# Hybrid RG-LRU and pooling block on 8 cores: tile 1's squares from transposed x, and x1 transposed by DMA in phase 2

## Chip, cores and metric

The kernel runs on all 8 cores of one Trainium2 chip; each core has 2 of the 16 sequences, all with the same program and no traffic between cores. The time is that of the slowest core, in microseconds (us). A core has TensorE (PE in the rows; PEld is its weight load), VectorE (DVE), ScalarE (ACT), GpSimd (POOL) and SyncE (SP), each with its own instruction stream that is worked off in order, and 16 DMA engines that serve the transfers which SP, ScalarE and GpSimd issue.

## What is computed

The reference, cut to what matters here (one layer, x of 16 x 2048 x 1024, p of 256 per position):

```python
h = rmsnorm(x, norm_g)
xa, ga, xb, gb, ma, mb = split(h @ w_in)
ya = rg_lru(causal_conv4(xa)) * silu(ga)
yb = (pool(xb) - xb) @ w_pool * scale * silu(gb)
merged = sigmoid(ma) * (ya @ w_proj_lru) + sigmoid(mb) * (yb @ w_proj_pool)
x = x + merged @ w_out
gate = sigmoid(rmsnorm(x, ple_norm_g) @ w_ple_gate)
x = x + gate * (p @ w_ple_proj)
return rmsnorm(x, final_g)
```

The x after the first residual is called x1 below, and the x after the gate x2.

## The kernel before

Every engine's program is written out by hand, and so are its semaphores: what stands in a loop body in some order is worked off in that order, and a wait holds up all that stands behind it on its engine.

Phase 1 (about 0 to 848 us) works on tiles of T = 512 positions, NT = 8 of them in all, the two sequences in turn, with features on the partitions. For each tile j and each of 8 feature blocks there is one q = 8j + s, 64 in all. In a loop over q, TensorE forms the projections of h (`project`, L591), the two gate products of the RG-LRU (L626, L628) and, 11 q later, the merge products with weights wp that are loaded again for each block. ScalarE copies and applies functions (xs, bx, ba, thi, be, thg, at the end of its q xcb, which TensorE's next L626 needs). VectorE does the convolution (L895), the scan (L985) and in the last q of a tile the norm of the next (L884). The squares for the norm of a tile come from x by rows, loaded into xin or xalt and squared by ScalarE with an accumulator (`square_rows`, L718). Tile 0 is another case: its squares are taken from transposed x, added on VectorE and summed over partitions by TensorE with a matrix of ones (ring place "rb", 0). Tile 1's rows (four blocks of 512 KB) are loaded by `load_rows1`, squared by `square_rows1` in q = 1 to 3, turned to a rstd by GpSimd, spread over a diagonal by VectorE (L975) and multiplied by ones on TensorE ("rb", 1).

Phase 2 (848 us to the end) works on NU = 32 tiles of U = 128 positions, now with positions on the partitions. In step t, TensorE forms d0 and d1 (the halves of m @ w_out, L676) of tile t; then for tile t-2 g0, e0, g1, e1 (halves of the gate product, L689, 8 matmuls each, and of p @ w_pe, L696, 2 each); then it transposes x1n of tile t-1 in eight pieces (L705). The six products of a step fill the six banks of PSUM in turn (`ring2`). VectorE adds the residual (L1034), does the gate block of tile t-2 (L1043 and L1046, twice), multiplies x1 of tile t by its rstd and the norm vector g2b into x1n (L1052) and x2 of tile t-2 into y (L1059). ScalarE does the two tanh of tile t-2 (L846), the copy of the transposed x1n out of PSUM (L853), the square of x1 of tile t (L858) and the square of x2 of tile t-2 (L865). GpSimd turns each sum of squares into a rstd with two small instructions (`rstd`, L463 and L466) and loads pT. SP loads x rows and m and stores y; a row buffer xr is taken by a new x load when the store of y out of it has landed, and there are five.

The weights w_out, w_pg and w_pe of phase 2 are cast to bfloat16 by DMAs through HBM during phase 1, and loaded by SP at q = 67 to 69, between the loads of wp.

Of the kernel before, what the change touches and what calls it, by code (L numbers as in the profile page):

```python
# [9 lines left out]
ALU = mybir.AluOpType  # L10
# [83 lines left out]
def build_program():  # L94
# [16 lines left out]
    g2_d = dt("ple_norm_g", [D], F32, kind="ExternalInput").ap()  # L111
# [5 lines left out]
    scr_wpg = dt("scr_wpg", [128, 8, D], BF16).ap()  # L117
    scr_wpe = dt("scr_wpe", [128, 2, D], BF16).ap()

    with ExitStack() as st:  # L120
# [3 lines left out]
        cst = sb("cst", [128, 120], F32)  # L124
        ident = sb("ident", [128, 128], BF16)
# [5 lines left out]
        x23 = hT[2][:].rearrange("p k t -> p (k t)").bitcast(F32).rearrange("p (b t) -> p b t", b=2)  # L131
        x1 = w_m[:, 8:16].rearrange("p b k n -> p (b k n)").bitcast(F32).rearrange("p (k t) -> p k t", k=8)
        x0 = sb("x0", [128, 8, T], F32)
        ya = [x0[:, 4 * i:4 * i + 4, :].bitcast(BF16).rearrange("p a (b t) -> p (a b) t", b=2) for i in range(2)]
        yb = [sb("yb%d" % i, [128, 4, T], BF16) for i in range(2)]
# [35 lines left out]
        with ExitStack() as s2:  # L171
# [9 lines left out]
            g2b = sb2("g2b", [128, D], F32)  # L181
            fg = sb2("fg", [128, D], F32)
            xr += [sb2("xr%d" % i, [128, D], F32) for i in (2, 3)]

            xr.append(sb2("xr4", [128, D], F32))
            mI += [sb2("mI%d" % i, [128, 8, 256], BF16) for i in (1, 2)]
            th = [sb2("th%d" % i, [128, 512], F32) for i in range(2)]
            x1n = [sb2("x1n%d" % i, [128, D], BF16) for i in range(3)]
            junk = sb2("junk", [128, D], BF16)
            x1nT = [sb2("x1nT%d" % i, [128, 8, U], BF16) for i in range(3)]  # L190
            pT = [sb2("pT%d" % i, [128, 2, U], BF16) for i in range(3)]
            bank2 = [ps2("qs%d" % i, [128, 512], F32) for i in range(NB2)]
            tp = [ps2("tp%d" % i, [128, 8, U], BF16) for i in range(2)]
# [912 lines left out]
```

## Time and profile before

| | us |
|---|---|
| median of 3 runs (lowest, highest) | 1134.02 (1133.58, 1134.55) |
| the profiled execution, its time | 1133.56 |
| its span on the slowest core, core 0 | 1132.0 |
| spans of the eight cores | 1120.9 to 1132.0 |

| engine | busy us | share of the span |
|---|---|---|
| TensorE matmuls | 1038.2 | 92% |
| VectorE | 883.2 | 78% |
| ScalarE | 704.6 | 62% |
| GpSimd | 377.5 | 33% |

The profile is of the slowest core in one execution. A timeline row gives the start, the time from the first start to the last end, the engine, the line and the tiles, and in brackets how long the engine was idle before it and who released it. Register, branch and semaphore instructions don't count as busy. TensorE's matmuls overlap: one of 512 columns has a duration of 0.38 us in the rows, and the next starts 0.216 us after it.

### The profile page before, as it was taken

What the parts mean: (1) busy time and instruction counts of PE and PEld (TensorE: products, weight loads), DVE (VectorE), ACT (ScalarE), POOL (GpSimd) and SP (SyncE); (2) the same over time, 40 slices, a digit from 0 to 9 for tenths busy, and PEclk for the clock granted to TensorE, in tenths of its full rate; (3) what the DMA queues carried; (4) which work ended last, traced back from release to release, by engine and by line L of the source; (5) the groups of instructions that cost most, each with busy time, mean ns of one, the idle gap of its engine ahead of it and who ended that gap; (6) DMA issues with size and microseconds to landing.
All of it is one profiled execution on the core that took longest, in us unless ns stands there. A gap on an engine that the chain in (4) does not pass through costs nothing.

```text
span 1132.0 us, 19199 instructions; the slowest of 8 cores (1120.9 to 1132.0 us)
## 1 busy us (share of the span) xinstructions
PE 1038.2 (92%) x4900; PEld 471.5 (42%) x4900; DVE 883.2 (78%) x1175; ACT 704.6 (62%) x1128; POOL 377.5 (33%) x656
## 2 busy tenths in 40 slices
PE   3746889999999899999999999999989999999993
PEld 0312333444444344444444444444434444444441
DVE  4659978989888788998888898778335777777774
ACT  3957866667777676776777767675214455555553
POOL 3524644323523332352333332232002333333331
PEclk9878998999999999999999999999999999999997
DMA  8965897436335533432542321112763555555541
GB/s 161 220 136 100 104 180 156 96 74 155 91 69 121 122 74 93 128 98 57 132 139 60 90 66 57 38 43 60 237 191 107 160 157 173 177 173 160 175 125 72
DMA packets 69516, 136.71 MB, mean 121 GB/s; under 512 B 7696, under 2 KB 29328, under 8 KB 69136
## 3 DMA queue, kind: packets, MB, share of 16 engines
q1 hardware_dynamic: 52096, 112.74, 33.3%
q0 software_dynamic: 15440, 21.11, 13.6%
q10 hardware_dynamic: 1872, 1.62, 0.8%
q8 instruction: 43, 0.70, 0.3%
q14 instruction: 65, 0.53, 0.2%
HBM read 128.23 MB, written 33.04 MB: 142 GB/s over the span
## 4 chain that ended last, share of the span: by engine, by line
PE 66%; DVE 12%; issue 8%; DMA 7%; ACT 4%; POOL 1%; DVEq 1%; SPq 0%; ACTq 0%; POOLq 0%
PE ps L591 45%; PE qs L676 8%; PE qs L689 7%; DMA xin<-x 5%; DVE bx L895 4%; DVE hT L884 3%; PE qs L696 2%; DMA wp<-scr_wp 1%; PE ps L628 1%; PE tp L705 1%; DVE th L1043 1%; PE ps L626 1%; ACT bx L778 1%; DMA x<-xT 1%; DVE bx L901 1%
## 5 line engine op out<-in xcount | busy, mean ns | idle before, releaser
L591 PE MATMUL ps<-hT,w_f_sb 128*128 128x512 bf16 x1528 | 369.6, 387 | 14.4 <-DVE hT L884 14.4
L895 DVE SCALAR_TENSOR_TENSOR bx<-xs,cst,bx 128x512 f32<-128x512 f32 x192 | 192.8, 1004 | 85.7 <-ACT bx L778 71.1
L591 PEld LDWEIGHTS ps<-hT,w_f_sb 128*128 128x128 bf16 x1528 | 151.7, 100 | 202.5 <-issue 31.1
L591 PE MATMUL ps<-hT,w_m_sb 128*128 128x512 bf16 x1024 | 232.2, 380 | 0.2 <-DVE sgb L959 0.2
L591 PEld LDWEIGHTS ps<-hT,w_m_sb 128*128 128x128 bf16 x1024 | 100.3, 98 | 122.0 <-issue 2.7
L591 PE MATMUL ps<-x,wp 128*128 128x512 bf16 x512 | 120.9, 379 | 3.3 <-DMA wp<-scr_wp 3.3
L689 PE MATMUL qs<-w_pg_sb,x1nT 128*128 128x512 bf16 x512 | 120.9, 379 | 2.6 <-ACT x1nT L853 2.6
L676 PE MATMUL qs<-w_out_sb,mI 128*128 128x512 bf16 x512 | 115.5, 379 | 0.3
L775 ACT ACTIVATE xs<-ps 128x512 f32<-128x512 f32 x64 | 37.9, 593 | 94.3 <-PE ps L591 88.4
L985 DVE TENSOR_TENSOR_SCAN be<-ba,carry,bx 128x512 f32<-128x512 f32 x64 | 84.2, 1315 | 14.4 <-DVE bx L901 14.4
L463 POOL TENSOR_SCALAR stat<-stat 128x1 f32<-128x1 f32 (+1 forms) x71 | 36.4, 513 | 173.3 <-ACT x1n L858 139.7
L547 POOL TENSOR_SCALAR be<-be 128x512 f32<-128x512 f32 x64 | 54.6, 853 | 118.9 <-ACT be L810 118.9
L846 ACT ACTIVATE th<-qs 128x512 f32<-128x512 f32 x64 | 38.1, 597 | 86.2 <-PE qs L689 86.2
L517 POOL COPY halo_a<-xs 128x3 f32<-128x3 f32 x64 | 16.3, 255 | 208.2 <-ACT xs L775 208.1
L942 DVE SCALAR_TENSOR_TENSOR tha<-tha,ps 128x512 f32<-128x512 f32 x64 | 43.7, 683 | 44.7 <-PE ps L591 44.2
L591 PEld LDWEIGHTS ps<-x,wp 128*128 128x128 bf16 x512 | 50.0, 98 | 63.9 <-issue 3.7
L689 PEld LDWEIGHTS qs<-w_pg_sb,x1nT 128*128 128x128 bf16 x512 | 49.9, 98 | 62.9 <-issue 2.9
L676 PEld LDWEIGHTS qs<-w_out_sb,mI 128*128 128x128 bf16 x512 | 48.7, 98 | 54.0 <-issue 0.9
L1052 DVE SCALAR_TENSOR_TENSOR x1n<-xr,stat,g2b 128x1024 bf16<-128x1024 f32 x32 | 41.1, 1285 | 31.6 <-POOL stat L466 31.6
L591 PE MATMUL ps<-yb,wp 128*128 128x512 bf16 x256 | 65.7, 379 | 0.0
L1059 DVE SCALAR_TENSOR_TENSOR xr<-xr,stat,fg 128x1024 f32<-128x1024 f32 x32 | 41.1, 1284 | 30.8 <-POOL stat L466 30.8
L815 ACT ACTIVATE tha<-ps 128x512 f32<-128x512 f32 x64 | 38.8, 606 | 41.8 <-PE ps L591 25.8
(114 smaller groups left out, 1671.6 us busy)
## 6 DMA issues: line engine op xcount, KB each, us to landing
wp<-scr_wp SPq DMA_DIRECT2D x56, 384.0 KB, 4.4
xr<-x SPq DMA_DIRECT2D x32, 512.0 KB, 3.6
y<-xr SPq DMA_DIRECT2D x32, 512.0 KB, 2.7
xT<-xT SPq DMA_DIRECT2D x48, 256.0 KB, 4.4
xin<-x SPq DMA_DIRECT2D x23, 512.0 KB, 5.9
m_scr<-mT SPq DMA_DIRECT2D x64, 128.0 KB, 2.2
mI<-m_scr SPq DMA_DIRECT2D x16, 512.0 KB, 4.5
w_f_sb<-w_in POOLq DMA_DIRECT2D x24, 256.0 KB, 19.8
```

What stands on the lines that cost most here:

```text
L547: e.tensor_scalar(out=be[r % 3][:], in0=be[r % 3][:], scalar1=1.0, scalar2=0.0, op0=ALU.min, op1=ALU.max).then_inc(p_cl, 1)
L591: ins = e.matmul(bank[:], lhsT=w[:, k, :], rhs=src[:, k, :], start=(k == 0), stop=(k == nk - 1))
L676: ins = e.matmul(bank[:], lhsT=mI[j % 3][:, k, (t % 2) * U:(t % 2) * U + U], rhs=w_out[:, k, h * 512:(h + 1) * 512], start=(k == 0), stop= ...
L689: ins = e.matmul(bank[:], lhsT=x1nT[b][:, k, :], rhs=w_pg[:, k, h * 512:(h + 1) * 512], start=(k == 0), stop=(k == 7))
L775: e.activation(out=xs[q % 2][:, 3:T + 3], in_=bank[:], func=AF.Copy).then_inc(a_xs, 1)
L815: e.activation(out=tha[:], in_=bank[:], func=AF.Tanh, scale=0.5).then_inc(a_tm, 1)
L846: e.activation(out=th[h][:], in_=bank[:], func=AF.Tanh, scale=0.5).then_inc(a_th, 1)
L895: e.scalar_tensor_tensor(out=y[:], in0=xs[q % 2][:, i:i + T], scalar=col(CW + i * 8 + q % 8), in1=y[:], op0=ALU.mult, op1=ALU.add).then_in ...
L942: e.scalar_tensor_tensor(out=tha[:], in0=tha[:], scalar=1.0, in1=bank[:], op0=ALU.add, op1=ALU.mult).then_inc(v_ma, 1)
L985: e.tensor_tensor_scan(out=be[p % 3][:], data0=ba[p % 3][:], data1=bx[p % 4][:], initial=carry[:, seq, sp:sp + 1], op0=ALU.mult, op1=ALU.a ...
L1052: e.scalar_tensor_tensor(out=x1n[t % 3][:], in0=xr[t % 5][:], scalar=stat2[:, 1, t:t + 1], in1=g2b[:], op0=ALU.mult, op1=ALU.mult).then_in ...
L1059: e.scalar_tensor_tensor(out=xr[i % 5][:], in0=xr[i % 5][:], scalar=stat2[:, 3, i:i + 1], in1=fg[:], op0=ALU.mult, op1=ALU.mult).then_inc( ...
```

## The change

**Tile 1's squares.** `load_rows1` and `square_rows1` go. SP loads the transposed x1 of tile 1 earlier (q = 0 to 2 in place of 1 to 4), ScalarE squares its eight blocks, VectorE adds them with the table SUMS, TensorE sums over partitions, and ScalarE makes the rstd with Ln and Exp, as for tile 0. The first row loads of tile 2 stand at q = 3 and not 4. TensorE's first product of each tile waits for the norm's pieces one by one.

**Phase 2.** x1 is no longer multiplied by the rstd and by the norm vector ahead of the gate product. ScalarE copies it to bfloat16 (x1b), SP transposes it by DMA from SBUF to SBUF (x1T), the norm vector is multiplied into w_pg when it is cast on ScalarE (q = 67 to 74, in pieces that SP loads as float32), and the rstd, with the factor 0.5 of the tanh, is the scale of the tanh. There are six row buffers, and y is made three steps after the residual in place of two.

The diff, cut to its core:

```diff
@@ SP
+                def transpose_x1(t):
+                    e.wait_ge(a_x1, 2 * t + 2)
+                    if t >= 1:
+                        e.wait_ge(d_t[(t - 1) % 3], 16 * ((t - 1) // 3 + 1))
+                    if t >= 3:
+                        u = use2["g1", t - 3]
+                        e.wait_ge(full2[u % NB2], u // NB2 + 1)
+                    e.dma_start_transpose(out=x1T[t % 3][:], in_=x1b[t % 3][:]).then_inc(d_t[t % 3], 16)
...
-                    if q in (1, 2, 3, 4):
-                        load_x1(2 * q - 2)
-                        load_x1(2 * q - 1)
-                    if 4 <= q < 8:
-                        load_rows(q - 4)
+                        for k in {0: (0, 1), 1: (2, 3, 4), 2: (5, 6, 7)}.get(q, ()):
+                            load_x1(k)
+                    if 3 <= q < 7:
+                        load_rows(q - 3)
...
-                        e.dma_start(out=w_pg[:], in_=scr_wpg).then_inc(d_wpg, 16)
...
+                    if q > NQ + GLAG and q - NQ - GLAG + 1 < 8:
+                        load_pg(q - NQ - GLAG + 1)
...
@@ GpSimd
-                for t in range(NU + 2):
+                for t in range(NU + 3):
                     if t < NU:
-                        rstd(stat2[:, 0, t:t + 1], stat2[:, 1, t:t + 1], a_s2, t + 1, p_r2, t, 1)
-                    if t >= 2:
-                        rstd(stat2[:, 2, t - 2:t - 1], stat2[:, 3, t - 2:t - 1], a_s3, t - 1, p_r3, t - 2, 1)
...
+                        rstd(stat2[:, 0, t:t + 1], stat2[:, 1, t:t + 1], a_s2, t + 1, p_r2, t, 1, 4.0)
+                    if t >= 3:
+                        rstd(stat2[:, 2, t - 3:t - 2], stat2[:, 3, t - 3:t - 2], a_s3, t - 2, p_r3, t - 3, 1)
...
@@ TensorE
-                    if 1 <= t <= NU:
-                        i = t - 1
-                        e.wait_ge(v_n2, i + 1)
-                        if i >= 2:
-                            e.wait_ge(a_t2, i - 1)
-                        for k in range(8):
-                            ins = e.transpose(tp[i % 2][:, k, :], x1n[i % 3][:, k * 128:(k + 1) * 128], ident[:])
-                        ins.then_inc(pe_t2, 1)
...
@@ ScalarE
                 for t in range(NU + 2):
+                    if t < NU:
+                        if t >= 3:
+                            e.wait_ge(d_t[t % 3], 16 * (t // 3))
                         for h in range(2):
+                            hs = slice(h * 512, (h + 1) * 512)
+                            e.wait_ge(v_x1, 2 * t + h + 1)
+                            e.activation(out=x1b[t % 3][:, hs], in_=xr[t % 6][:, hs], func=AF.Copy).then_inc(a_x1, 1)
...
+                        if h == 0 and t < NU:
+                            square_x1(t)
```

In VectorE's loop the line of y moves from the end of the step to the place right behind the residual, for tile t-3. Two places in the order show it.

GpSimd, one step in the middle of phase 2 (a_s2 counts ScalarE's squares of x1, a_s3 those of x2), before:

```order
L463 TENSOR_SCALAR stat<-stat 128x1 [waits a_s2]
L466 TENSOR_TENSOR stat<-stat,cst 128x1 [waits p_r2]
L463 TENSOR_SCALAR stat<-stat 128x1 [waits a_s3]
L466 TENSOR_TENSOR stat<-stat,cst 128x1 [waits p_r3]
L569 DMA pT<-pT 128x256 [waits qs_full3]
```

The order is the same after the change (lines 468, 471 and 568), but the second pair now belongs to tile t-3 where it belonged to t-2.

VectorE, one step in the middle of phase 2, before (p_r2 and p_r3 are GpSimd's rstd of x1 and of x2):

```order
L1034 SCALAR_TENSOR_TENSOR xr<-qs,xr 128x512 [waits d_xr0,qs_full4]
L1034 SCALAR_TENSOR_TENSOR xr<-qs,xr 128x512 [waits qs_full5]
L1043 SCALAR_TENSOR_TENSOR th<-th,qs 128x512 [waits qs_full1,a_th]
L1046 SCALAR_TENSOR_TENSOR xr<-th,xr 128x512 [waits v_th]
L1043 SCALAR_TENSOR_TENSOR th<-th,qs 128x512 [waits qs_full3,a_th]
L1046 SCALAR_TENSOR_TENSOR xr<-th,xr 128x512 [waits v_th]
L1052 SCALAR_TENSOR_TENSOR x1n<-xr,stat,g2b 128x1024 [waits p_r2]
L1059 SCALAR_TENSOR_TENSOR xr<-xr,stat,fg 128x1024 [waits p_r3]
```

and with the change:

```order
L1021 SCALAR_TENSOR_TENSOR xr<-qs,xr 128x512 [waits d_xr0,qs_full4]
L1021 SCALAR_TENSOR_TENSOR xr<-qs,xr 128x512 [waits qs_full5]
L1028 SCALAR_TENSOR_TENSOR xr<-xr,stat,fg 128x1024 [waits p_r3]
L1037 SCALAR_TENSOR_TENSOR th<-th,qs 128x512 [waits qs_full1,a_th]
L1042 SCALAR_TENSOR_TENSOR xr<-th,xr 128x512 [waits v_th,a_s2,a_x1]
L1037 SCALAR_TENSOR_TENSOR th<-th,qs 128x512 [waits qs_full3,a_th]
L1042 SCALAR_TENSOR_TENSOR xr<-th,xr 128x512 [waits v_th,a_s2,a_x1]
```

The product with the rstd and g2b is gone, and y stands between the residual and the gate block.

ScalarE, one step in the middle of phase 2 with the change (v_x1 and v_x2 are VectorE's residual and gate block, d_t the DMA transposes):

```order
L838 ACTIVATE x1b<-xr 128x512 [waits d_t1,v_x1]
L838 ACTIVATE x1b<-xr 128x512 [waits v_x1]
L847 ACTIVATE th<-qs,stat 128x512 [waits p_r2,qs_full0,v_x2]
L718 ACTIVATE junk,stat<-xr 128x1024 [waits a_s2]
L847 ACTIVATE th<-qs,stat 128x512 [waits qs_full2,v_x2]
L855 ACTIVATE junk,stat<-xr 128x1024 [waits v_x2,a_s3]
```

Before, a step was two tanh, the copy out of PSUM, the square of x1 and the square of x2, in that order; now the copies of x1 stand first and the square of x1 between the two tanh.

## Rows read from the trace of the kernel before

**Rows 1.** Busy time by stretches (us, count), TensorE's granted clock, DMA share, GB/s.

```profile
60.00:90.00 30.00, 13.83 (x52) 5.67 (x51) 16.10 (x23) 16.08 (x26) 8.56 (x15) 0.72 0.63 128
...
780.00:840.00 60.00, 56.73 (x263) 25.59 (x262) 25.39 (x37) 13.78 (x23) 0.37 (x2) 1.00 0.69 213
...
1000.00:1050.00 50.00, 50.00 (x269) 24.14 (x268) 38.34 (x49) 27.02 (x44) 17.70 (x31) 1.00 0.52 168
```

**Rows 2.** Timelines of SP, ScalarE and TensorE at the start.

```profile
55.94 0.54 SPq L301 DMA_DIRECT2D xin<-x  x1
...
72.90 1.06 ACT L718 ACTIVATE xin<-xin 128x1024 f32<-128x1024 f32 x1 [12.46 <-DMA xin<-x]
...
83.69 0.58 PE L626 MATMUL ps<-xcb,w_a_sb 128*128 128x512 bf16 x1 [16.17 <-ACT xcb L833]
```

**Rows 3.** Timeline of a step of phase 2, TensorE.

```profile
1004.10 0.61 PE L705 MATMUL tp<-ident,x1n 128*128 128x128 bf16 x8
...
1004.55 3.62 PE L676 MATMUL qs<-w_out_sb,mI 128*128 128x512 bf16 x16
...
1012.32 0.61 PE L705 MATMUL tp<-ident,x1n 128*128 128x128 bf16 x8
```

**Rows 4.** The same timeline, ScalarE and VectorE.

```profile
999.59 1.06 ACT L865 ACTIVATE junk<-xr 128x1024 bf16<-128x1024 f32 x1 [0.89 <-DVE xr L1046]
...
1000.56 0.19 ACT L865 ACTIVATION_READ_ACCUMULATOR junk<-xr 128x1 f32 x1
...
1001.83 0.60 ACT L846 ACTIVATE th<-qs 128x512 f32<-128x512 f32 x1 [1.08 <-PE qs L689]
...
1002.47 1.28 DVE L1059 SCALAR_TENSOR_TENSOR xr<-xr,stat,fg 128x1024 f32<-128x1024 f32 x1 [0.86 <-POOL stat L466]
...
1003.67 1.28 DVE L1034 SCALAR_TENSOR_TENSOR xr<-qs,xr 128x512 f32<-128x512 f32 x2
...
1004.87 0.68 DVE L1043 SCALAR_TENSOR_TENSOR th<-th,qs 128x512 f32<-128x512 f32 x1
...
1007.04 0.69 DVE L1046 SCALAR_TENSOR_TENSOR xr<-th,xr 128x512 f32<-128x512 f32 x1
...
1007.88 1.06 ACT L865 ACTIVATE junk<-xr 128x1024 bf16<-128x1024 f32 x1 [0.96 <-DVE xr L1046]
...
1015.32 0.71 DVE L1046 SCALAR_TENSOR_TENSOR xr<-th,xr 128x512 f32<-128x512 f32 x1
```

**Rows 5.** Timeline of ScalarE, a copy from float32 to bfloat16 and what follows.

```profile
41.83 0.62 ACT L833 ACTIVATE xcb<-bx 128x512 bf16<-128x512 f32 x1
42.35 1.04 ACT L731 ACTIVATE xT<-xT 128x1024 f32<-128x1024 f32 x1
```

**Rows 6.** Timeline at the end: a rstd with no other engine busy.

```profile
1121.58 0.19 ACT L865 ACTIVATION_READ_ACCUMULATOR junk<-xr 128x1 f32 x1
1121.93 0.19 POOL L463 TENSOR_SCALAR stat<-stat 128x1 f32<-128x1 f32 x1 [5.64 <-ACT junk L865]
1122.27 0.55 POOL L466 TENSOR_TENSOR stat<-stat,cst 128x1 f32<-128x1 f32 x1
1122.93 1.28 DVE L1059 SCALAR_TENSOR_TENSOR xr<-xr,stat,fg 128x1024 f32<-128x1024 f32 x1 [2.46 <-POOL stat L466]
```

**Rows 7.** Timeline at the entry of phase 2, TensorE.

```profile
847.88 7.07 PE L676 MATMUL qs<-w_out_sb,mI 128*128 128x512 bf16 x32
...
860.05 1.89 PE L689 MATMUL qs<-w_pg_sb,x1nT 128*128 128x512 bf16 x8
```

**Rows 8.** DMA issues in 1000 to 1100 us: count, KB each, median us to landing.

```profile
y<-xr SPq DMA_DIRECT2D x12, 512.0 KB, 2.7
```

**Rows 9.** Timeline of ScalarE in q = 5, a table load.

```profile
78.17 1.28 ACT L790 ACT_TABLE_LOAD   x1
```

**Rows 10.** Waits of TensorE over the span: total, times, longest.

```profile
PE ps L591 <- DVE hT L884: 14.4, 5, 9.1
...
PE ps L591 <- DMA wp<-scr_wp: 3.3, 1, 3.3
```

More of the change, by code:

```diff
@@ L134, in build_program @@
         ya = [x0[:, 4 * i:4 * i + 4, :].bitcast(BF16).rearrange("p a (b t) -> p (a b) t", b=2) for i in range(2)]
+        sq1 = [sq4[:, k, :] for k in range(4)] + [x0[:, k, :] for k in range(4, 8)]
         yb = [sb("yb%d" % i, [128, 4, T], BF16) for i in range(2)]
@@ L780, in _ @@
                     if q == 5:
[L781 to L783 removed]
+                        spread_rms(1)
                     r = q - 1
@@ L833, in _ @@
                         e.activation(out=xcb[q % 2][:], in_=bx[q % 4][:], func=AF.Copy).then_inc(a_xcb, 1)
-                    for b in {1: (0,), 2: (1,), 3: (2, 3)}.get(q, ()):
-                        square_rows1(b)
+                    if NQ + GLAG <= q < NQ + GLAG + 8:
+                        k = q - NQ - GLAG
+                        if k == 0:
+                            filled1(e, "ga", NQ - 1)
+                        e.wait_ge(d_st[k % 2], 16 * (k // 2 + 1))
+                        e.activation(out=w_pg[:, k, :], in_=stage[k % 2][:], func=AF.Copy, scale=col(G2 + k)).then_inc(a_wpg, 1)
+                    for k in {1: (0, 1), 2: (2, 3, 4), 3: (5, 6, 7)}.get(q, ()):
+                        e.wait_ge(d_xc[k], 32)
+                        if k == 4:
+                            e.wait_ge(v_h, 8)
+                        e.activation(out=sq1[k], in_=x1[:, k, :], func=AF.Square).then_inc(a_s1, 1)
                 e.wait_ge(v_m, NQ)
@@ L839, in _ @@
                 for t in range(NU + 2):
-                    if t >= 2:
-                        i = t - 2
+                    if t < NU:
+                        if t >= 3:
+                            e.wait_ge(d_t[t % 3], 16 * (t // 3))
                         for h in range(2):
+                            hs = slice(h * 512, (h + 1) * 512)
+                            e.wait_ge(v_x1, 2 * t + h + 1)
+                            e.activation(out=x1b[t % 3][:, hs], in_=xr[t % 6][:, hs], func=AF.Copy).then_inc(a_x1, 1)
+                    for h in range(2):
+                        if t >= 2:
+                            i = t - 2
+                            if h == 0:
+                                e.wait_ge(p_r2, 2 * i + 2)
                             bank = filled2(e, "g%d" % h, i)
@@ L971, in _ @@
                         norm(*c)
-                    if q == 4:
-                        e.wait_ge(p_s1, 2)
-                        for b in range(4):
-                            e.tensor_scalar(out=thb[:, b * 128:(b + 1) * 128], in0=tha[:, 0:128],
-                                            scalar1=stat1[:, 1, 1, b:b + 1], scalar2=None, op0=ALU.mult).then_inc(v_s0, 1)
+                    for a, b, n in SUMS.get(q, ()):
+                        e.wait_ge(a_s1, max(a, b) + 1)
+                        if n:
+                            e.wait_ge(v_s1, n)
+                        e.tensor_tensor(out=sq1[a], in0=sq1[a], in1=sq1[b], op=ALU.add).then_inc(v_s1, 1)
                     if 0 <= p < NQ:
@@ L1026, in _ @@
                                                    op0=ALU.mult, op1=ALU.subtract).then_inc(v_df, 1)
-                for t in range(NU + 2):
+                for t in range(NU + 3):
                     if t < NU:
-                        a = t % 5
-                        e.wait_ge(d_xr[a], 16 * (t // 5 + 1))
+                        a = t % 6
+                        e.wait_ge(d_xr[a], 16 * (t // 6 + 1))
                         for h in range(2):
@@ L1087 @@
         "w_ple_gate": chunks(first["w_ple_gate"]), "w_ple_proj": chunks(first["w_ple_proj"]),
-        "ple_norm_g": first["ple_norm_g"], "final_g": f32(inputs["final_g"]),
+        "final_g": f32(inputs["final_g"]),
     }
```

245 lines of the change are left out of this document (100 added, 145 removed).

## Prediction, before the changed kernel was run

> **What bounds the kernel now.** I read the table by stretches first, then the list of waits of TensorE, then two timelines: the start on ScalarE and SP, and one steady step of phase 2 on all engines. In the third stretch of 30 us TensorE is busy for 13.8 of them; in the middle of phase 2 for 50.0 of 50 [rows 1]. So there are two places to look at.
>
> At the start ScalarE stands still for 12.5 us until the rows of tile 2 are in xin (L718), a load that SP issued only at 55.94 us, 17.0 before ScalarE could start; TensorE then waits 16.2 us for xcb, which stands behind it on ScalarE [rows 2].
>
> In phase 2 TensorE repeats itself every 8.22 us: the eight transposes start at 1004.10 and again at 1012.32, and from their start to the W_out product behind them it is 0.45 us [rows 3]. The other 36 matmuls of a step take 8.22 - 0.45 = 7.77, 0.216 each. So phase 2 is TensorE's. But a second loop is as long. VectorE ends the gate block of one tile at 1007.73 and of the next at 1016.03, 8.30 us later [rows 4]: ScalarE squares x2, GpSimd makes the rstd, VectorE writes y, adds the residual of the next tile (L1034), and does the next gate block. Whoever takes work from TensorE here gets only what this loop lets go. That is the point of the case.
>
> **The change, phase 2.** TensorE loses 0.45 us in each of 32 steps, 14.4 us, if nothing else becomes late. VectorE loses the x1n multiplication and ScalarE the copy out of tp, but ScalarE gets two copies of 128x512. The order of three programs changes, and this is where I choose.
>
> ScalarE, in iteration t: two copies of x1(t), which wait for VectorE's residual of the same t; tanh of half 0 of tile t-2; square of x1(t); tanh of half 1; square of x2(t-2). GpSimd: rstd of x1(t), and only then rstd of x2(t-3). VectorE: residual of t, then y(t-3), which waits for that second rstd, then the gate block of t-2, then the residual of t+1. So y(t-3), whose own square is long done, stands on GpSimd behind an rstd that waits for ScalarE's square of x1(t), and that waits for what VectorE did just before. The gate block, and with it the next residual, is queued behind y. The loop from one gate block's end to the next, by rows of before:
>
> - end of the block to ScalarE's start, 0.15 (1007.73 to 1007.88) [rows 4]
> - square of x2, 1.06 [rows 4]. VectorE's residual runs beside it and isn't in the sum
> - two copies of x1, 0.52 each by the distance of a copy of that form to the next instruction (41.83 to 42.35) [rows 5]: 1.04. Then a tanh, 0.60 of which the last 0.10 overlap as with the copy [rows 4, 5]: 0.50
> - square of x1 with its accumulator read, 1.16 (a square of that size, 999.59 to 1000.75) [rows 4]
> - rstd of x1, from the accumulator's end to the next engine's start: 1.16 where VectorE is idle (1121.77 to 1122.93) [rows 6], 1.72 where it is busy (1000.75 to 1002.47) [rows 4]. VectorE is idle in this wait, so I take 1.16
> - rstd of x2 right behind it: a gap of 0.15, then 0.34 and 0.55 [rows 6]: 1.04; by the busy case 0.56 more
> - y until the next instruction, 1.20 (1002.47 to 1003.67), and the gate block, 2.86 (1004.87 to 1007.73) [rows 4]
>
> Sum 0.15 + 1.06 + 1.04 + 0.50 + 1.16 + 1.16 + 1.04 + 1.20 + 2.86 = **10.17 us**, and 11.3 with two busy rstds. That is 2.4 us over TensorE's 7.77, so the new period is 10.17: +1.95 us a step. The same kind of sum for the order of before (0.15 + 1.16 + 1.72 + 1.20 for y + 1.20 for the residual + 2.86 = 8.29) gives the 8.30 that the rows show, which is why I trust it. The loop turns in full 29 times; the last turns have no x1 and are about as before. 29 x 1.95 = 56.6. At the entry, the first gate product starts after three W_out products, 48 matmuls or 10.35 us, where it came after 12.17 (847.88 to 860.05) [rows 7]: -1.8. Phase 2: **+55** (+47 with a period of 9.9, +87 with 11.3).
>
> The DMA transposes themselves I cost at nothing. No row shows one. The nearest row of phase 2 is the store of y, 2.7 us for 512 KB, twice their bytes [rows 8]; far off, the 17.0 us of xin in the crowded start would be 8.5 for half the bytes [rows 2]. They are chained, each waits for the one before, and one is issued a step, after the copies. So one may take the whole period of 10 us, and its gate product comes two steps later. From 2.7 to 8.5 the sum doesn't change; I take 3. Behind its wait on SP are queued the store of y(t-3), which VectorE gives later anyway, and the x load of tile t+3, which has over a step to spare; the sixth row buffer pays for the later y. The DMA engines are busy 0.52 of this stretch [rows 1].
>
> The Trainium skill, "VectorE: DVE Perf Modes", section "The three transpose paths", gives 1309 ns for a 128x128 bf16 transpose by DMA. If eight of these cost eight times that, one would take 10.5 us and the chain would be the period (a rival below). "DMA: Bandwidth & Descriptors", section "Latency and other measured facts", gives 261 GB/s as the effective rate, by which 256 KB would move in 1.0 us and nothing would change. No run so far shows which.
>
> **The change, start and phase 1.** Tile 1's 2 MB of rows are no longer read. ScalarE squares the transposed x1 instead: 8 squares of 128x512, by the 0.52 of a copy of that size 4.2 us, for 4 of 128x1024, 4.6 by the 1.16 above. VectorE adds seven times in place of four small multiplications; it is busy for 16.1 of 30 us in this stretch, which covers that [rows 1]; without cover it would be some 3 us. The load of tile 2's rows stands one q earlier on SP, issued at about 46 and not at 55.94, and 2 MB less stand ahead of it. Even with 12 us it lands when ScalarE asks, at 60.4, so the 12.5 us go. Given back: an Ln with a table load of its own and an Exp in q = 5 in place of one copy, 1.3 for the table [rows 9] and one more instruction of 128x512, together 2. Some more may be lost to the adds. Net **-9** (-12.5 to 0).
>
> At each tile's first product TensorE now waits piece by piece. It waited 14.4 us in five places, 9.1 of them once [rows 10], where VectorE is late and stays so. One wait gives back at most seven matmuls, 1.5 us. **-3** (-6 to 0). Once the weight load wp is late by 3.3 us [rows 10], behind 2 MB of w_pg on SP; w_pg now comes in eight pieces over eight steps, as float32. **-2** (-3.3 to 0). Its eight casts lie on ScalarE in a stretch where it is busy for 13.8 of 60 us [rows 1].
>
> **Sum.** The profiled execution has a span of 1132.0 and took 1133.56 us; the median of the runs is 1134.02. 1133.6 + 55 - 9 - 3 - 2 = 1174.6; I say 1175. Ends of the terms: 1133.6 + 47 - 22 = 1159, and 1133.6 + 87 = 1221.
>
> **Rivals.**
>
> *The transposes set the period* (0.12). The chain decides from 10.2 us each. For it: they move in small pieces, beside DMA engines that are busy half of the time. Against: plain DMAs of twice the bytes take 2.7. At 12 us plus the issue of 0.3 the period is 12.3, and the time 1175 + 29 x 2.1 = 1236. The skill's 1309 ns, taken eight times, would give 1175 + 29 x 0.6 = 1192.
>
> *TensorE's clock falls* (0.06). With a period of 10.17 TensorE is idle 2.4 us in each. At the lower of the two levels, 1.2 GHz, its 36 matmuls would take 15.5 us, and the time would be 1175 + 29 x 5.3 = 1330. Rows show both: the wait of 3.3 us for wp lies in a stretch with a granted clock of 1.00, and the stretch with the wait of 16.2 us has 0.72 [rows 1, 2, 10]. Gaps like the first are what I expect.
>
> *The time falls, because the loop has 2 us of slack that I don't see* (0.08). Place: y(t-3) on VectorE finds its rstd ready. It decides at a period of 8.22; at 7.77 it gives all: 32 x 0.45 + 1.8 = 16 less, with the start 1133.6 - 16 - 14 = 1104. Against it: even with the second rstd at no cost the loop is 9.1.
>
> *Phase 2 loses only what the start gains*, within 0.2%, at a period of 8.8 (0.02).
>
> The forecast has 0.72. With 0.12 and 0.06 that makes slower 0.90; less than 0.2% a measurement of this kernel can't tell from no change. The range runs from the low end of the forecast to the slow transposes at 12 us: 1158 to 1236 leaves out the fast case, the low clock and a tail.
>
> **What would show it.** In the profile of the changed kernel: a period of 10.0 to 10.6 in phase 2; VectorE idle about 5 us before y (L1028), released by GpSimd (L471); GpSimd's L468 waiting for the square of x1 (L718); TensorE idle 2 to 3 us in each step, its matmuls still 0.216 apart; ScalarE's wait of 12.5 us gone. It is wrong if VectorE doesn't wait before L1028 (the fast case), if TensorE waits for a DMA before the gate product at L682 (slow transposes), or if its matmuls stand 0.43 apart (the clock).

## The result, and the profile after

The changed kernel takes 1187.07 us, the median of 4 runs (1181.59 to 1189.78). The kernel before, run beside it, takes 1134.06 (1133.58 to 1134.55, 4 runs): a ratio of 1.0461 (95% interval 1.0424 to 1.0499). It is slower by 53 us. Its profiled execution took 1181.59 us with a span of 1179.7, so it is the fastest of the four; all that follows is read from it, and it lies 5.5 us under the median. In some executions, whatever the kernel, the cores of one die show a lower granted clock and take some per cent longer; the ratios and their intervals leave these out and a few medians below contain them, so where both are given the ratio counts.

First the page of the profile: busy time, the chain of work that ended last by engine, and two of the groups.

```profile
## 1 busy us (share of the span) xinstructions
PE 1049.7 (89%) x4644; PEld 458.5 (39%) x4644; DVE 845.4 (72%) x1145; ACT 717.0 (61%) x1170; POOL 344.7 (29%) x644
...
PE 53%; issue 15%; DVE 14%; ACT 8%; POOL 4%; DMA 4%; DVEq 1%; ACTq 0%; SPq 0%; POOLq 0%
...
L1028 DVE SCALAR_TENSOR_TENSOR xr<-xr,stat,fg 128x1024 f32<-128x1024 f32 x32 | 41.1, 1284 | 149.6 <-POOL stat L471 149.6
...
L468 POOL TENSOR_SCALAR stat<-stat 128x1 f32<-128x1 f32 (+1 forms) x70 | 13.4, 192 | 263.2 <-ACT junk L718 242.5
```

Then the waits of TensorE in phase 2, 900 to 1100 us (total, times, longest):

```profile
PE qs L689 <- DVE th L1037: 34.4, 19, 2.4
PE qs L669 <- DVE xr L1021: 3.2, 14, 0.6
```

VectorE stands idle for 149.6 us ahead of its 32 scalings of y, all of it released by GpSimd's rstd, and GpSimd stands for 242.5 us waiting for ScalarE's square of x1. TensorE waits about 1.8 us in each of 19 steps for a PSUM bank that the gate block has to empty. No wait of TensorE for a transpose is in the list. The stretches that answer to [rows 1]:

```profile
60.00:90.00 30.00, 24.99 (x96) 10.09 (x95) 28.52 (x41) 26.70 (x43) 13.40 (x23) 0.87 0.45 90
780.00:840.00 60.00, 57.86 (x268) 25.87 (x266) 21.27 (x31) 22.55 (x32) 2.50 (x5) 1.00 0.76 233
1000.00:1050.00 50.00, 38.44 (x173) 16.14 (x172) 23.39 (x32) 20.78 (x39) 10.23 (x25) 1.00 0.59 157
```

At the start TensorE is now busy for 25.0 of 30 us where it was 13.8; in phase 2 for 38.4 of 50 where it was 50.0. The span falls into two parts at each core's first product with W_out (L676 before, L669 after). Over the eight cores of the profiled executions, phase 1 ended at 836.8 to 847.9 us before, 842.0 in the mean, and at 825.8 to 831.6 now, 829.0 in the mean: **-13.0**. What is left of the span was 283.6 to 284.3, mean 283.9, and is 346.8 to 348.8, mean 347.6: **+63.7**. Between the slowest cores the two make 47.7 (1132.0 to 1179.7), 3.0 less than between the means.

One step of phase 2, the timeline of core 1, in the order of the loop that the prediction adds up. ScalarE, GpSimd and VectorE answer to [rows 4], TensorE to [rows 3]:

```profile
1004.85 1.28 DVE L1028 SCALAR_TENSOR_TENSOR xr<-xr,stat,fg 128x1024 f32<-128x1024 f32 x1 [4.89 <-POOL stat L471]
1006.05 0.68 DVE L1037 SCALAR_TENSOR_TENSOR th<-th,qs 128x512 f32<-128x512 f32 x1
...
1006.98 0.69 DVE L1042 SCALAR_TENSOR_TENSOR xr<-th,xr 128x512 f32<-128x512 f32 x1 [0.24 <-DVE th L1037]
1006.99 0.59 PE L689 MATMUL qs<-w_pe_sb,pT 128*128 128x512 bf16 x2 [2.14 <-DVE th L1037]
...
1008.51 0.69 DVE L1042 SCALAR_TENSOR_TENSOR xr<-th,xr 128x512 f32<-128x512 f32 x1 [0.24 <-DVE th L1037]
...
1009.35 1.06 ACT L855 ACTIVATE junk<-xr 128x1024 bf16<-128x1024 f32 x1 [6.06 <-DVE xr L1042]
...
1009.95 3.61 PE L669 MATMUL qs<-w_out_sb,mI 128*128 128x512 bf16 x16 [0.21 <-DVE xr L1021]
...
1010.40 1.13 ACT L838 ACTIVATE x1b<-xr 128x512 bf16<-128x512 f32 x2
1011.44 0.67 ACT L847 ACTIVATE th<-qs,stat 128x512 f32<-128x512 f32 x1
1012.01 1.04 ACT L718 ACTIVATE junk<-xr 128x1024 bf16<-128x1024 f32 x1
1012.96 0.19 ACT L718 ACTIVATION_READ_ACCUMULATOR junk<-xr 128x1 f32 x1
...
1013.32 0.18 POOL L468 TENSOR_SCALAR stat<-stat 128x1 f32<-128x1 f32 x1 [8.02 <-ACT junk L718]
...
1014.29 0.19 POOL L468 TENSOR_SCALAR stat<-stat 128x1 f32<-128x1 f32 x1
...
1015.29 1.28 DVE L1028 SCALAR_TENSOR_TENSOR xr<-xr,stat,fg 128x1024 f32<-128x1024 f32 x1 [4.89 <-POOL stat L471]
```

From y to y it is 10.44 us. The links: y 1.20 (1004.85 to 1006.05), gate block 3.15 (to 1009.20), 0.15, square of x2 1.05, two copies 1.04, tanh 0.57, square of x1 1.14 (1012.01 to 1013.15), both rstds 2.14 (to 1015.29). They add up to 10.44, each starting where the one before ends: a closed loop through VectorE, ScalarE and GpSimd, with TensorE outside it. The matmuls themselves are as fast as before (16 from 1009.95 on in 3.61).

The DMA issues of 1000 to 1100 us (count, KB each, median us to landing), which answer to [rows 8]:

```profile
y<-xr SPq DMA_DIRECT2D x9, 512.0 KB, 2.9
...
x1T<-x1b SPq DMA_TRANSPOSE x10, 3.3
```

A transpose of 256 KB has landed 3.3 us after its issue. In SP's timeline, the issue itself:

```profile
1001.28 1.22 SPq L353 DMA_TRANSPOSE x1T<-x1b  x1
```

It takes 1.22 us of SP. At the start [rows 2, 9] the load of xin goes out at 49.94 us, not 55.94. ScalarE's timeline there, from the square of these rows to the end of the norm of tile 1:

```profile
64.60 1.04 ACT L703 ACTIVATE xin<-xin 128x1024 f32<-128x1024 f32 x1
...
69.46 1.28 ACT L711 ACT_TABLE_LOAD   x1
70.76 0.69 ACT L711 ACTIVATE rbc<-ps,cst 128x512 f32<-128x512 f32 x1
71.54 0.63 ACT L713 ACTIVATE rbc<-rbc 128x512 f32<-128x512 f32 x1
72.19 1.28 ACT L773 ACT_TABLE_LOAD   x1
```

The square that waited 12.46 us does not wait. Of the two table loads around Ln and Exp only the one at L711 is new: the kernel before has 66 loads in all (32, 32, 1 and 1 by line), the changed one 67. The waits of TensorE over the span that answer to [rows 2, 10]:

```profile
PE ps L621 <- ACT xcb L816: 17.4, 7, 6.3
...
PE ps L592 <- DVE hT L873: 7.0, 3, 6.2
```

The longest wait for xcb, 16.2 us, has become 6.3, the 14.4 us in five waits for hT are 7.0 in three, and the wait for wp is gone.

### The profile page after: what moved, and what is told of

Read it like the earlier page. It is cut to its first block, busy times and chain, and to the rows that moved or that the text cites. A ratio compares the mean times of both kernels' runs of the same rounds, so it can differ in the third digit from the quotient of the medians.

```text
span 1179.7 us, 18944 instructions; the slowest of 8 cores (1172.6 to 1179.7 us)
## 1 busy us (share of the span) xinstructions
PE 1049.7 (89%) x4644; PEld 458.5 (39%) x4644; DVE 845.4 (72%) x1145; ACT 717.0 (61%) x1170; POOL 344.7 (29%) x644
## 4 chain that ended last, share of the span: by engine, by line
PE 53%; issue 15%; DVE 14%; ACT 8%; POOL 4%; DMA 4%; DVEq 1%; ACTq 0%; SPq 0%; POOLq 0%
PE ps L592 49%; DVE th L1037 4%; DVE bx L884 3%; POOL stat L471 3%; ACT junk L718 3%; DVE hT L873 2%; DVE xr L1021 2%; ACT th L847 1%; DMA xin<-x 1%; ACT x1b L838 1%; DMA w_m_sb<-xT 1%; POOL stat L468 1%; PE ps L623 1%; PE ps L621 1%; DVE bx L890 1%
## 5 line engine op out<-in xcount | busy, mean ns | idle before, releaser
L592 PE MATMUL ps<-hT,w_f_sb 128*128 128x512 bf16 x1536 | 377.2, 390 | 10.1 <-DVE hT L873 7.0
L1028 DVE SCALAR_TENSOR_TENSOR xr<-xr,stat,fg 128x1024 f32<-128x1024 f32 x32 | 41.1, 1284 | 149.6 <-POOL stat L471 149.6
L855 ACT ACTIVATE junk<-xr 128x1024 bf16<-128x1024 f32 x32 | 33.8, 1057 | 186.7 <-DVE xr L1042 186.7
L682 PE MATMUL qs<-w_pg_sb,x1T 128*128 128x512 bf16 x512 | 132.5, 406 | 0.0
L669 PE MATMUL qs<-w_out_sb,mI 128*128 128x512 bf16 x512 | 116.4, 381 | 7.2 <-DVE xr L1021 4.0
L972 DVE TENSOR_TENSOR_SCAN be<-ba,carry,bx 128x512 f32<-128x512 f32 x64 | 83.8, 1309 | 15.1 <-DVE bx L890 15.1
L468 POOL TENSOR_SCALAR stat<-stat 128x1 f32<-128x1 f32 (+1 forms) x70 | 13.4, 192 | 263.2 <-ACT junk L718 242.5
L689 PE MATMUL qs<-w_pe_sb,pT 128*128 128x512 bf16 x128 | 41.2, 405 | 50.5 <-DVE th L1037 50.5
L682 PEld LDWEIGHTS qs<-w_pg_sb,x1T 128*128 128x128 bf16 x512 | 52.6, 103 | 68.3 <-issue 14.1
L669 PEld LDWEIGHTS qs<-w_out_sb,mI 128*128 128x128 bf16 x512 | 49.1, 98 | 74.3 <-issue 20.3
L800 ACT ACTIVATE thb<-ps 128x512 f32<-128x512 f32 x64 | 38.6, 602 | 34.4 <-PE ps L592 34.4
```

The costliest lines, as they stand in the source:

```text
L592: ins = e.matmul(bank[:], lhsT=w[:, k, :], rhs=src[:, k, :], start=(k == 0), stop=(k == nk - 1))
L669: ins = e.matmul(bank[:], lhsT=mI[j % 3][:, k, (t % 2) * U:(t % 2) * U + U], rhs=w_out[:, k, h * 512:(h + 1) * 512], start=(k == 0), stop= ...
L682: ins = e.matmul(bank[:], lhsT=x1T[b][:, k, :], rhs=w_pg[:, k, h * 512:(h + 1) * 512], start=(k == 0), stop=(k == 7))
L689: ins = e.matmul(bank[:], lhsT=pT[b][:, k, :], rhs=w_pe[:, k, h * 512:(h + 1) * 512], start=(k == 0), stop=(k == 1))
L800: e.activation(out=thb[:], in_=bank[:], func=AF.Tanh, scale=0.5).then_inc(a_tm, 1)
L972: e.tensor_tensor_scan(out=be[p % 3][:], data0=ba[p % 3][:], data1=bx[p % 4][:], initial=carry[:, seq, sp:sp + 1], op0=ALU.mult, op1=ALU.a ...
```

## The experiments

My theory: the closed loop sets 10.44 us, and it exists only because y(t-3) stands, on GpSimd and on VectorE, behind x1(t). The rivals: the transposes, or a slower clock, set the period. The first four kernels cut the loop at single places or do one part of the change alone. Each group of kernels ran beside the kernel before on its own chip (medians there 1138.0, 1135.8 and 1132.5), so it is the ratios that compare across groups.

**GpSimd's order.** The rstd of the old tile's x2 ahead of that of the new tile's x1.

```diff
+                    if t >= 3:
+                        rstd(stat2[:, 2, t - 3:t - 2], stat2[:, 3, t - 3:t - 2], a_s3, t - 2, p_r3, t - 3, 1)
                     if t < NU:
                         rstd(stat2[:, 0, t:t + 1], stat2[:, 1, t:t + 1], a_s2, t + 1, p_r2, t, 1, 4.0)
-                    if t >= 3:
-                        rstd(stat2[:, 2, t - 3:t - 2], stat2[:, 3, t - 3:t - 2], a_s3, t - 2, p_r3, t - 3, 1)
```

> The changed kernel with one edit: in GpSimd's loop of phase 2 the rstd of x2(t-3) stands ahead of the rstd of x1(t). Theory (the loop over GpSimd's order sets the period of 10.44 us): y finds its rstd ready, VectorE's wait before L1028 goes from 4.9 us to under 0.3, the period falls to TensorE's own 36 x 0.216 = 7.77, and the time to about 1187 - 30 x 2.67 = 1107 (1100 to 1113). Rival (the DMA transposes set the period): their landing of 3.3 us isn't touched, so the period stays at 10.4 and the time at 1187. Rival (too much work on ScalarE or VectorE): a period between, 9 to 10 us, 1140 to 1170.

1110.09 us, ratio 0.9768 (0.9731 to 0.9805): faster than the kernel before, by two lines that change places. The timeline of its core 1, ScalarE's square of x2 in two steps, and y:

```profile
1000.10 1.06 ACT L855 ACTIVATE junk<-xr 128x1024 bf16<-128x1024 f32 x1 [1.87 <-DVE xr L1042]
...
1002.42 1.28 DVE L1028 SCALAR_TENSOR_TENSOR xr<-xr,stat,fg 128x1024 f32<-128x1024 f32 x1 [0.35 <-POOL stat L471]
...
1007.87 1.06 ACT L855 ACTIVATE junk<-xr 128x1024 bf16<-128x1024 f32 x1 [1.88 <-DVE xr L1042]
```

Its stretch from 1000 to 1050 us, with the columns of [rows 1]:

```profile
1000.00:1050.00 50.00, 50.00 (x233) 22.70 (x232) 34.23 (x45) 30.78 (x53) 15.28 (x32) 1.00 0.85 212
```

The period is 7.77 us, exactly the 36 matmuls of [rows 3]; VectorE waits 0.35 before y and not 4.89; TensorE is busy for 50.0 of 50. What is left of the span behind the first W_out product is 267.6 to 271.5 us over the cores, mean 269.1, where it was 283.9 before and 347.6 in the changed kernel. TensorE's 14.4 us of transposes are now really gained. The same DMA transposes are in it. TensorE's granted clock in this stretch is 1.00. So the loss of the changed kernel is this order, and neither rival.

**VectorE's order.** y(t-3) behind the gate block of the turn instead of ahead of it.

```diff
...
-                        e.wait_ge(p_r3, 2 * i + 2)
-                        e.scalar_tensor_tensor(out=xr[i % 6][:], in0=xr[i % 6][:], scalar=stat2[:, 3, i:i + 1], in1=fg[:],
-                                               op0=ALU.mult, op1=ALU.mult).then_inc(v_y, 1)
                     if 2 <= t <= NU + 1:
...
                                                    op1=ALU.add).then_inc(v_x2, 1)
+                    if t >= 3:
...
+                        e.wait_ge(p_r3, 2 * i + 2)
+                        e.scalar_tensor_tensor(out=xr[i % 6][:], in0=xr[i % 6][:], scalar=stat2[:, 3, i:i + 1], in1=fg[:],
+                                               op0=ALU.mult, op1=ALU.mult).then_inc(v_y, 1)
```

> The changed kernel with one edit: on VectorE y(t-3) stands behind the gate block of t-2 instead of ahead of it; GpSimd's order is that of the changed kernel. Theory: the same loop is opened at another link, because the gate block no longer waits for the rstd. By the durations in the trace a period of 7.77 (residual, copies, tanh, square, two rstds and y come to about 7.5), time 1100 to 1115. Rival (GpSimd's order is slow for a reason of its own, not through what waits behind y): still 10 us and 1187. Rival (transposes): 1187.

1109.57 us, ratio 0.9771 (0.9728 to 0.9815). TensorE is busy for 49.6 of 50 us, and what is left of the span behind the first W_out product is 266.6 us in the mean. GpSimd still waits for the square of x1, 119.6 us in 24 times between 900 and 1100, but almost nobody waits for GpSimd now (VectorE once, 1.3 us). The loop is cut by either edit; one is enough.

**Two waits less.** The last addition of the gate block waits in the changed kernel also for the two readers of x1.

```diff
                             e.wait_ge(v_th, 2 * i + h + 1)
-                            e.wait_ge(a_s2, i + 1)
-                            e.wait_ge(a_x1, 2 * i + 2)
```

> The changed kernel without VectorE's two extra waits before the second instruction of the gate block (for the square of x1 and for the copies, both long done, and implied by the wait for the tanh ahead of it). In the trace that instruction starts 0.24 us after its predecessor's end, with one wait it was 0.10. If the extra waits cost this, the period falls by 2 x 0.14 = 0.28 to 10.16, which is the period that was forecast, and the time by 29 x 0.28 = 8, to 1179. If the 0.24 us have another cause, nothing changes.

1179.22 us, ratio 1.0378 (1.0337 to 1.0419). The timeline, y, the gate block's first half and the next y:

```profile
998.29 1.28 DVE L1028 SCALAR_TENSOR_TENSOR xr<-xr,stat,fg 128x1024 f32<-128x1024 f32 x1 [4.89 <-POOL stat L471]
999.50 0.68 DVE L1037 SCALAR_TENSOR_TENSOR th<-th,qs 128x512 f32<-128x512 f32 x1
1000.28 0.69 DVE L1040 SCALAR_TENSOR_TENSOR xr<-th,xr 128x512 f32<-128x512 f32 x1
...
1008.46 1.28 DVE L1028 SCALAR_TENSOR_TENSOR xr<-xr,stat,fg 128x1024 f32<-128x1024 f32 x1 [4.89 <-POOL stat L471]
```

Period 10.17. The addition starts 0.10 us after the multiplication's end, as in the kernel before, and not 0.24. Both semaphores have long been at their values in the changed kernel, so two waits that wait for nothing cost 0.14 us at each half, and the period is 0.27 longer by them. What is left of the span is 339.8 us in the mean, 7.8 less than in the changed kernel.

**The start alone**, on the kernel before: tile 1's squares from the transposed x1, the earlier load of xin, the waits piece by piece. The core of the edit:

```diff
-                    for b in {1: (0,), 2: (1,), 3: (2, 3)}.get(q, ()):
-                        square_rows1(b)
+                    for k in {1: (0, 1), 2: (2, 3, 4), 3: (5, 6, 7)}.get(q, ()):
+                        e.wait_ge(d_xc[k], 32)
...
+                        e.activation(out=sq1[k], in_=x1[:, k, :], func=AF.Square).then_inc(a_s1, 1)
```

> The kernel before with the change's part in phase 1 alone: tile 1's squares from transposed x, rows of tile 2 loaded one q earlier, TensorE's piecewise waits at each tile's first product; phase 2 and its weights as before. Theory: phase 2 starts at about 848 - 12 = 836 us, and keeps its length, so the time is 1134 - 12 = 1122 (1117 to 1127); the wait for xin of 12.5 us is gone, the late weight load wp of 3.3 us stays. If w_pg's new loading and not the head gave most of the earlier start of phase 2 (the first W_out product came at 831 in place of 848), the gain is under 5 us.

1131.34 us, ratio 0.9936 (0.9908 to 0.9965): 7.3 us gained (4 to 10), not 12. Phase 1 ends at 836.2 in the mean of the cores, 5.8 sooner. Part of the stall stayed; the list of waits of core 1:

```profile
PE ps L608 <- ACT xcb L807: 20.1, 9, 6.5
...
ACT xin L700 <- DMA xin<-x: 14.4, 5, 6.0
```

ScalarE still waits 6.0 us at one of these loads, and TensorE still 20.1 in all for xcb, where it was 31.2 in eight times before (core 0). Over the eight cores, ScalarE's longest wait for rows in xin was 9.2 to 12.5 us before and is 3.5 to 6.0 here: the 12.5 of [rows 2] was that of the slowest core alone.

**All but the start.** The changed kernel with the start of the kernel before (the edit above the other way round).

> The change without its part for the start: phase 2, the gate weights with the norm vector and the six row buffers as in the changed kernel, tile 1's squares from the rows as before. The start alone gave -7.3 us, so if the parts add up this takes 7 us more than the changed kernel: 1194 (1188 to 1200), ratio 1.048 to 1.058, with the first product with W_out on the slowest core some 8 us later than in the changed kernel and the period 10.4. If the parts do not add up (phase 2 waits anyway for what the start delays), it equals the changed kernel, 1187.

1189.98 us, ratio 1.049 (1.0428 to 1.0551). Phase 1 ends at 832.7 in the mean, 9.3 us sooner than in the kernel before; the rest takes 348.4. The loss of phase 2 (+64.5) is thus there without the start as well. With the 5.8 of the start alone the 9.3 make 15.1, against 13.0 measured with both. But this measure moves from kernel to kernel: the three that leave the changed kernel's phase 1 as it is (GpSimd's order, VectorE's order, two waits less) end it at 834.9, 831.7 and 834.3 in the mean, up to 5.9 later than the 829.0 of the changed kernel. So it is not shown whether the start or the other edits are worth more in phase 1. Nor did I take the other edits apart, such as the casts that GpSimd no longer issues or the w_pg that no longer passes through DRAM.

**Each transpose twice, three times, in a chain.** Each repetition writes the same result again, and SP waits for each before it issues the next. The core of the edit:

```diff
-                    e.dma_start_transpose(out=x1T[t % 3][:], in_=x1b[t % 3][:]).then_inc(d_t[t % 3], 16)
+                    for r in range(2):
+                        if r >= 1:
+                            e.wait_ge(d_t[t % 3], 32 * (t // 3) + 16 * r)
+                        e.dma_start_transpose(out=x1T[t % 3][:], in_=x1b[t % 3][:]).then_inc(d_t[t % 3], 16)
```

> The changed kernel with each DMA transpose of phase 2 done twice, the second issued when the first has landed; the result is the same. One transpose lands 3.3 us after its issue in the trace of the changed kernel, so a tile's two take about 6.8 to 7.5 us of a period of 10.44, and SyncE waits some 3.5 us more in a step. My theory (the loop over the two squares and GpSimd's order sets the period, the transposes are hidden): period 10.4 to 10.6, time 1180 to 1195, ratio 1.04 to 1.055. The rival, that the transposes or what they move set the period: one takes then about 10 us of its queue per tile, and two would give a period of 14 us or more and a time above 1280.

1198.25 us, ratio 1.054 (1.0484 to 1.0595): 3 us above the times that I had expected, at the end of the ratios. The cores differ. On cores 0 to 3 y comes every 10.47 to 10.56 us in the mean from 900 to 1060, where the changed kernel has 10.46 to 10.49, and on core 2 four steps from 943.89 to 985.67 are 10.44 or 10.45 each. On cores 4 to 7 it is 10.87 to 11.20, and on core 7, the slowest, y comes at 952.00 and 1042.82 eight turns later, 11.35 us each: above the 10.4 to 10.6 of my expectation. TensorE waits for x1T on both, 11.0 us in eight times of 100 on core 2 and 13.2 in eight on core 7, which it did not in the changed kernel. So the second transpose is hidden on half of the cores and not quite on the others; why these differ is open. The rival's 14 us and 1280 are far.

> The kernel with GpSimd's two rstds in the other order (period 7.77 us, TensorE the bound, transposes landing in 4.1 us), and each transpose done twice in a chain. Two take 8.2 us by that landing time, and some 0.1 to 0.3 between them: just above the period, if the next tile's first cannot begin before this tile's second has landed. So the threshold: between no change (1110) and a period of 8.6 (30 times 0.8 us more: 1135). I take 1130. The rival (transposes far from any bound) expects 1110; the rival that they are the bound already expects a period of 15 and above 1300.

Ratio 1.0421 (1.0373 to 1.047), some 1184 us by it. I had expected 1110 to 1135, so this is a miss. y comes at 950.73 and 1047.76 nine turns later, 10.78 us each. Here is SP's timeline of that kernel, core 1:

```profile
963.94 6.59 SPq L356 DMA_TRANSPOSE x1T<-x1b  x2
970.62 0.52 SPq L429 DMA_DIRECT2D y<-xr  x1
973.63 0.34 SPq L338 DMA_DIRECT2D xr<-x  x1
974.17 5.81 SPq L356 DMA_TRANSPOSE x1T<-x1b  x2
980.08 0.51 SPq L429 DMA_DIRECT2D y<-xr  x1
```

From one chained pair to the next it is 10.2 to 11.9 us between 941 and 1050. In that time SP issues the pair and waits between the two for the first to land (5.8 to 7.2), issues the store of y, and waits some 3 us until that store has landed, since the x load of the next turn fills the buffer that it reads. It waited 62 of 100 us at these two places, and its list of waits has no other: it never waits for ScalarE's copies, so SP is the bound. One of the two waits is for a transpose to land, so the experiment mixes a transpose's own cost with what SP has to wait for besides. The loads of mI stand in the same queue; TensorE waited for them 11.8 us in four times of 100, and 8.3 in six for x1T.

> As the kernel before this one in the list, with each transpose done three times in a chain: 3 times 4.1 and twice 0.2 is 12.7 us per tile, at the unloaded landing time of 3.3 it is 10.3. Now the transposes set the period of phase 2: 10.3 to 12.7 us in place of 7.77, over 30 tiles 76 to 148 us, so 1186 to 1258; TensorE then waits at its first product with the transposed x1 for the DMA in every tile. If it stays under 1140, the landing time read from the profile is not what a transpose costs its queue.

Ratio 1.1339 (1.1284 to 1.1395); the 18 scalings of y from 876.0 to 1109.8 us are 13.75 apart. Above the range as well. TensorE waited 22.3 of 100 us for x1T and 9.0 for mI, but the same two waits of SP are in it (44.4 for the chained transposes and 17.8 for the store of y), so it does not price the transposes either.

**Extra transposes that nobody reads.** So the cost was measured without these waits of SP: the loads stand behind the transpose, and one or two further transposes of the tile before go to spare buffers. SP waits only for the extra ones of the turn before, and ScalarE for those that read the buffer which it is about to fill. All three kernels have GpSimd's mended order. The edit for one extra:

```diff
+                    if t >= 1:
+                        for r in range(1):
+                            if t >= 2:
+                                e.wait_ge(d_spr[r], 16 * (t - 1))
+                            e.dma_start_transpose(out=spr[r][:], in_=x1b[(t - 1) % 3][:]).then_inc(d_spr[r], 16)
```

> The mended order with the loads behind the turn's transpose and no extra transpose, the base for the two kernels before it in the list. SyncE no longer waits for the store of y ahead of the transpose (75 us of such waits in 200 in the mended order). TensorE sets the period of 7.77 already, so 1105 to 1112, ratio 0.974 to 0.979.

> GpSimd's order mended, the x-row and mI loads issued behind the turn's transpose, and in each turn one extra transpose of the tile before into a spare buffer that nobody reads, without SyncE waiting for it: what a transpose costs the DMA engines alone. In the stretch from 900 to 1050 us the 16 DMA engines were busy 0.53 of before's 8.22 us and 0.595 of the changed kernel's 10.44: 4.4 and 6.2 us, so a transpose takes 1.8 us of all 16. In the mended order it is 0.87 of 7.77, 6.8. One more gives 8.6 us per tile: just above the 7.77 of TensorE. If that is right the DMA engines set the period, 8.4 to 9.2, and the time is 1130 to 1155. If the busy share is only packets waiting in line and a transpose costs less, the period stays 7.77 and the time 1110.

> The same with two extra transposes in each turn. By 1.8 us of all DMA engines for each: 10.4 us per tile (up to 11.5 at the 2.4 us that a transpose adds in the mended order), so some 1190 to 1225. If the engines are not the bound, TensorE's 7.77 stays and 1110.

Without an extra one the ratio is 0.9733 (0.9653 to 0.9812) and the period 7.77 (the square of x2, 949.34 to 1034.81 in eleven steps). With one: 0.9838 (0.9715 to 0.9961) and 7.79 (949.07 to 1034.72). With two: 1.0138 (1.0085 to 1.0192) and 8.99 (y, 904.85 to 1048.76 in sixteen). What is left of the span behind the first W_out product, in the mean of the cores, is 268.6, 270.6 and 298.6 us: the 31 extra transposes of the second kernel cost 2.0 us together, the 62 of the third 30. A stretch of the kernel with one extra, columns of [rows 1]:

```profile
1000.00:1050.00 50.00, 49.99 (x233) 22.51 (x232) 34.33 (x46) 29.59 (x51) 16.23 (x33) 1.00 1.09 244
```

And its main DMA queue from 900 to 1050 us (packets, MB, share of 16 engines):

```profile
q1 hardware_dynamic: 47754, 35.31, 102.5%
```

My 1130 to 1155 for one extra was wrong, and so was 1190 to 1225 for two (some 1148 by the ratio), both from the same arithmetic: I took the DMA share for a use of capacity, and here it reads 1.09 while TensorE is busy for 49.99 of 50 us. A share above one can't be capacity in use; that it counts packets which lie beside each other on an engine is my reading, not shown. The intervals of the base and of the kernel with one extra overlap, so the times don't tell them apart.

With three transposes a tile TensorE waits, at the rows of m (for mI 14.7 us in eight times of 150). That the DMA engines are full is one explanation. Another is SP's issue: the load of mI stands behind the turn's transposes, which on cores 1, 3 and 5 hold SP for 5.6 us a turn with two extra ones and 3.1 to 3.2 with one, so it goes out 4.6 to 7.4 us behind the first of them and not 3.3 to 4.5. Its own landing is hardly slower (6.3 to 6.4 us against 6.0 to 6.3), that of x1T is (5.8 to 6.1 against 4.3 to 4.4). No run separates the two.

**All three edits of the first runs together.**

> The changed kernel with all three edits of the first runs together: GpSimd takes the rstd of x2 first, VectorE scales y behind the gate block, and the last addition of the gate block no longer waits for the two squares. Each of the first two alone brought the period to 7.77 us, in which TensorE is busy without a gap (1110.1 and 1109.6). If TensorE is the bound there, the three together give the same, 1105 to 1112, ratio 0.974 to 0.979. If the chain over GpSimd and VectorE were still what sets 7.77, they would give less, 1095 to 1104.

1105.04 us (1102.68 to 1109.3), ratio 0.9726 (0.9691 to 0.9761), with TensorE busy for 49.5 of 50 us from 1000 to 1050. Its interval overlaps with that of each edit alone, so nothing further is shown to be gained: TensorE is the bound. Its ratio is the lowest of all kernels here, 2.7% under the kernel before, but the kernel with the loads later (0.9733) can't be told from it.

## Why the prediction came out as it did

The forecast of 1175 us stands against 1187.07, inside 1158 to 1236 and on the right side. Against the profiled execution, by which its sum was made, it is 1174.6 against 1181.6. By its own steps:

- **The loop.** The links are the right ones, in the right order, and all but two came within 0.06 us. One term is mis-sized: the gate block was put at 2.86, from the kernel before, and is 3.15; the run without the two waits gives the 0.27 back. The tanh is 0.57 for 0.50, the two rstds are 2.14 for 2.20. Period 10.44 for 10.17.
- **Phase 2**: +55 forecast, +63.7 measured. Of the 8.7, 0.27 x 29 = 7.8 is the period. That the change put two more waits ahead of L1042 stands in the order of VectorE's program, and the prediction didn't cost them at all. That is the step of the sum for phase 2 that failed.
- **Why the loop exists.** The argument was that y(t-3) is held by GpSimd's order alone. Right: swapping the two rstds gives 7.77, and by the ratios (1.0461 and 0.9768) it takes 79 us off the changed kernel. The case in which y finds its rstd ready was named at 1104 us and given 0.08; as the code stands it didn't come, and with two lines swapped it did, at 1110.
- **The transposes at nothing.** Right: they land in 3.3 us where 3 was taken, TensorE doesn't wait for one in this core's list (once 0.3 us on another core), and a second one in each tile costs 2.0 us over the whole of phase 2, 0.06 a step. The Trainium skill, "VectorE: DVE Perf Modes", section "The three transpose paths", has 1309 ns for one of 128x128; my estimate of 10.5 us took eight of them one after another. Here the whole landed in 3.3, so the price doesn't multiply by blocks. That rival, like the one at 12 us, fell. The other estimate, 1.0 us, is not the landing time either.
- **The clock.** The rival at 1.2 GHz throughout did not come: 16 matmuls take 3.61 us as before. But it isn't untouched: the granted clock is 0.93 from 900 to 1000 us and 1.00 from 1000 to 1050, with a gap of 2.1 us in each step. It cost no step that I can point to. Eight matmuls from 986.56 us on take 3.19 us instead of 1.89, yet their step, from y at 983.62 to y at 994.06, is 10.44 long like the others: TensorE stands outside the loop. A few steps are 10.7 to 10.8 long (994.06 to 1004.85 is one), and there the 0.35 more lie on VectorE, where L1042 starts 0.59 us behind its predecessor at 996.54 instead of 0.24. What puts them there is open.
- **Start and phase 1**: -14 forecast, -13.0 in the mean of the cores of this execution, and -7 to -10 in the three kernels above with the same phase 1, on another chip, where the kernel before takes 4 us more and has no profile. So part of the agreement is luck, and the terms under it are not right. The start with its piecewise waits was -12 and is -6 to -7 by the run with the start alone. The step that failed there is "so the 12.5 us go": SP issued the load at 49.9 us and not at 46, the 12.5 was the wait of the slowest core where the others had 9.2 to 10.8, and a wait of 3.5 to 6.0 us stayed. (In the changed kernel it is 2.4 to 3.8, in the one with GpSimd's order 2.7 to 5.7.) The rest was put at -2 and is -9 by the run without the start. The two misses went in opposite directions and nearly cancelled. What makes the other -9 is open.

The rest of the distance to the median, 5.5 us, is the spread of the changed kernel, whose four runs differ by 8 us where those of the kernel before, beside them, differ by 1.

## What to carry to other kernels

When a tile's work is spread over several turns, follow each engine's program order once around for the oldest tile: an instruction whose input is long done can still stand behind a newer tile's wait, and two such places close a loop that no single engine's busy time shows. Here rows of the old kernel gave the loop to within 0.3 us, and moving two lines turned 4.6% slower into 2.3% faster. Where an experiment stretches one operation, check that the queue which issues it isn't what gets stretched.

## What was unexpected

- Two more waits on semaphores that were satisfied long before delay the start of a VectorE instruction from 0.10 to 0.24 us after its predecessor's end. In a closed loop that is 8 us of 1180.
- A DMA transpose of 128x1024 bfloat16 within SBUF lands in 3.3 us and holds SP for 1.22 us to issue, where a plain DMA of 512 KB holds it 0.33. With GpSimd's order mended it lands in 4.1 (950 to 1050 us), in traffic of 214 GB/s.
- The DMA share of a stretch can read 1.09 with TensorE busy for 49.99 of 50 us; 245 GB/s were moved from 900 to 1050 us in that kernel, and 238 in the same stretch of the kernel with three transposes a tile, in which TensorE waited for mI.
